# Opening of a float32 two-block transformer kernel: first loads over three queues, the first tile rounded in halves, TensorE's pieces reordered

## The chip, the cores and the metric

The kernel runs on one core of one Trainium2 chip. The metric is the device time of one launch in microseconds; of the kernel before there are three timed runs, and their median is 2533.41 us.

## The reference, cut to what matters

The function is two transformer blocks on 256 tokens (plus 16 meta tokens) of width 2048, all in float32. What the opening computes is the start of the first block: a normalisation with gain and the projection to keys, queries, values and gate.

```python
def rms_norm(x, g):
    xf = x.astype(jnp.float32)
    y = xf * lax.rsqrt(jnp.mean(xf * xf, axis=-1, keepdims=True) + NORM_EPS)
    return (y * g.astype(jnp.float32)).astype(x.dtype)
...
def diff_attn_layer(x, norm_g, w_in, w_out, ...):
    h = rms_norm(x, norm_g)
    q, k, v, gate = jnp.split(h @ w_in, 4, axis=-1)
    q = partial_rope(q.reshape(B, L, 2 * A_HEADS, A_HEAD_DIM), cos, sin)
    k = partial_rope(k.reshape(B, L, 2 * A_HEADS, A_HEAD_DIM), cos, sin)
...
```

After it come the attention of this layer, its output projection, a second layer with a sliding window, and a second block with three mixers and a feed-forward part. None of that is touched by the change.

## The kernel before, in words

All large products are matrix products of 128 x 128 weight pieces with tokens. Weights come from memory as tiles of 2048 x 128 numbers (391 tiles, each in two DMAs of 512 KB, "slots"); `raw` holds four slots, that is two tiles. A float32 product is made of three products of rounded numbers: weights are split into a high part `wh` (rounded by ScalarE, `round_weights`, L194 to L207) and a remainder `wl` (raw minus `wh`), tokens into `hh` and `hl`. A tile then needs 16 x 3 matmuls: `wh`x`hh`, `wh`x`hl`, `wl`x`hh`. In the main part the remainder is made by GpSimd (L3093), for the first two tiles by VectorE (L826). The row factor of the normalisation is multiplied in later, so the products can start before it is known.

Semaphores set the order: `raw_in[s]` counts landed slots of the even or the odd tile, `hi_done` the rounded tiles, `lo_done` the remainders by half tile, `tile_done` the finished tiles. SyncE's queue loads a slot again when the remainder of that slot is made (L3022, L3017).

The opening, in which everything below takes place:

- `xT` receives the tokens in four quarters of 544 KB (`x_in[k]`), `P` the parameters (125 KB, gains among them), `C` the constants (2032 KB). All are issued on SyncE's queue, in the order P, tokens 0, weights 0 and 1, tokens 1, 2, 3, weights 2 and 3, C (L3000 to L3013).
- ScalarE, `start_act` (L780): the high parts of token quarters 0, 2 and 3 (scaled by the gain, L788), the whole first tile (L204) after quarter 0, the second tile after quarter 3, then the squares of all tokens (L796).
- VectorE, `start_dve` (L800): `rest(k)` is the remainder of a token quarter (L811, four instructions); quarter 1's high part is VectorE's (L818). Order: rest 0, high 1, rest 1, 2, 3, then the four weight remainders of both tiles (L826), then the additions of the squares (L836, names a0, a1, a2, f1, s15), of which the last is what the row factor waits for.
- TensorE: 30 spins (matmuls of a constant, `spin`, L357) before anything has landed, then `start_pe` (L860): pieces of both tiles by `part` (L332), each piece of index 0 to 3 made of eight matmuls (high x high and high x remainder of four k), each of index 4 and 5 of eight with the weight remainder. Eleven more spins stand between the first pieces. Then, in `attn_a_pe` at the third tile, `factor_a.pe_sum` (the six small L354 records) adds the squares across partitions; it waits for the addition s15 and for C. Everything later on TensorE stands behind it.

Of the kernel before, what the change touches and what calls it, by code (L numbers as in the profile page):

```python
# [123 lines left out]
def build(nc, w, x, params, consts, lora, rows, out, spill):  # L124
    with ExitStack() as ctx:
# [67 lines left out]

        def round_weights(act, phase_name, t, i=0, per=0):  # L194
# [5 lines left out]
            act.wait_ge(raw_in[m % 2], 32 * (m // 2 + 1) + 16 * per * i)  # L200
# [525 lines left out]
        SI = phase("start", a="h0 h1 h2 h3 h4 h5 q0 q1 q2 q3 qs ns0 ns1",  # L726
# [53 lines left out]
        def start_act(act):  # L780
            A = SI["a"]
            act.wait_ge(eps_set, 7)
            nc.scalar.activation(st[:, 63:64], eps[:, 3:4], ACT.Square)
            act.wait_ge(p_in, 16)
            for n, k in enumerate((0, 2, 3)):
# [5 lines left out]
                if k == 0:  # L791
                    round_weights(act, "a", 0)
# [6 lines left out]
        def start_dve(dve):  # L799
# [60 lines left out]
        def start_pe(pe):  # L860
            V = SI["v"]
            for t, k in ((0, 0), (0, 1), (0, 2), (0, 3), (1, 0), (1, 1), (0, 4), (0, 5), (1, 2), (1, 3), (1, 4),
                         (1, 5)):
                if k < 4:
                    pe.wait_ge(V.sem, V.at(f"l{k}"))
                ins = part(pe, "a", t, k, ps[:, t, :], hh, hl, NT)
                if t == 0 and k < 3:
                    spin(3, og[:, 0, 0:128], (5, 3, 3)[k])
                if k == 5:
                    ins.then_inc(tile_done, 1)  # L870
# [1837 lines left out]
        def mix_act(act):  # L2708
# [290 lines left out]
        def _(sp):  # L2999
            def tokens(k):  # L3000
                sp.dma_start(xT[:, 4 * k:4 * k + 4, :], x[:, 4 * k:4 * k + 4, :]).then_inc(x_in[k], 16)

            def weights(s):
                sp.dma_start(raw[:, s, :, :].rearrange("p a b -> p (a b)"), w[:, s, :]).then_inc(raw_in[s // 2], 16)
            sp.dma_start(P[:, :], params).then_inc(p_in, 16)
            tokens(0)
            weights(0)
            weights(1)
# [285 lines left out]
```

## Time and profile before

| | |
|---|---|
| median of three runs | 2533.41 us (2533.29 to 2537.16) |
| the profiled execution's own time | 2534.15 us |
| its span | 2532.4 us |
| TensorE busy | 2501.7 us, 99% of the span |
| GpSimd busy | 1884.9 us, 74% |
| ScalarE busy | 1223.4 us, 48% |
| VectorE busy | 966.1 us, 38% |
| DMA | 426.43 MB, mean 168 GB/s |

The profiled execution is the one that all rows are read from. Its own time is 1.75 us above the span (what lies around the first and last instruction) and 0.74 us above the median. Times in rows are microseconds from the start of the span.

### The profile page before, as it was taken

How to read it: one execution, taken by the hardware profiler on the slowest of the kernel's cores; microseconds unless marked ns; L12 is line 12 of the kernel's file. 1: busy time of each engine (PE TensorE's matmuls, PEld its weight loads, DVE VectorE, ACT ScalarE, POOL GpSimd, SP SyncE). 2: the span in 40 equal slices, each digit the busy share in tenths (PEclk: the TensorE clock that was granted, in tenths of full speed). 3: DMA queues.
4: the chain of work that ended last, by engine and by line, in shares of the span. 5: the costliest groups of instructions: out<-in, count | busy, mean ns of one | idle time of the engine just before them, and what ended most of it. 6: DMA issues, size and time to landing. Idle time of an engine off the chain costs nothing.

```text
span 2532.4 us, 52588 instructions
## 1 busy us (share of the span) xinstructions
PE 2501.7 (99%) x21712; PEld 2368.9 (94%) x21712; DVE 966.1 (38%) x1504; ACT 1223.4 (48%) x1512; POOL 1884.9 (74%) x782
## 2 busy tenths in 40 slices
PE   9999999999999999999999999999999999999998
PEld 9999999999999999899999998999998998998986
DVE  6455454326555341226454553251551220210212
ACT  5544545565766555454435353445453443443443
POOL 4777777677666887676667675888698888888886
PEclk9999999999999999999999999999999999999999
DMA  6455555455444666455455454666566666666664
GB/s 237 143 157 150 159 158 155 147 166 156 146 150 135 182 188 202 149 166 158 141 151 153 139 158 127 178 205 195 156 191 178 181 206 190 185 183 192 185 189 150
DMA packets 119608, 426.43 MB, mean 168 GB/s; under 512 B 12784, under 2 KB 17008, under 8 KB 119152
## 3 DMA queue, kind: packets, MB, share of 16 engines
q1 hardware_dynamic: 114560, 416.58, 55.1%
q10 hardware_dynamic: 4848, 6.82, 0.8%
q8 instruction: 171, 2.80, 0.4%
q14 instruction: 29, 0.24, 0.0%
HBM read 419.15 MB, written 4.19 MB: 167 GB/s over the span
## 4 chain that ended last, share of the span: by engine, by line
PE 85%; issue 5%; POOL 5%; DVE 3%; ACT 1%; DMA 0%; POOLq 0%; SPq 0%; DVEq 0%; ACTq 0%
PE ps L354 14%; PE ps L225 14%; PE ps L223 14%; PE ps L232 14%; PE ps L246 5%; PE ps L256 5%; PE ps L248 5%; POOL wl L3093 5%; PE ps L2047 2%; PE ps L345 2%; PE ps L340 2%; PE ps L341 2%; PE ps L948 1%; PE ps L1939 1%; PE ps L1947 1%
## 5 line engine op out<-in xcount | busy, mean ns | idle before, releaser
L3093 POOL TENSOR_TENSOR wl<-raw,wh 128x1024 fp32r<-128x1024 f32 x776 | 1880.0, 2445 | 630.3 <-ACT wh L204 626.1
L204 ACT ACTIVATE wh<-raw 128x2048 fp32r<-128x2048 f32 x390 | 746.1, 1913 | 688.5 <-DMA raw<-weights 242.7
L223 PE MATMUL ps<-hh,wh 128*128 128x256 f32 (+1 forms) x2672 | 653.5, 284 | 0.8 <-ACT wh L204 0.7
L225 PE MATMUL ps<-hl,wh 128*128 128x256 f32 (+1 forms) x2672 | 651.0, 283 | 0.0
L223 PEld LDWEIGHTS ps<-hh,wh 128*128 128x128 f32 x2672 | 502.7, 188 | 5.8 <-issue 4.2
L225 PEld LDWEIGHTS ps<-hl,wh 128*128 128x128 f32 x2672 | 503.3, 188 | 0.2
L232 PE MATMUL ps<-hh,wl 128*128 128x256 f32 (+1 forms) x2672 | 347.7, 282 | 0.0
L232 PEld LDWEIGHTS ps<-hh,wl 128*128 128x128 f32 x2672 | 331.6, 188 | 0.5 <-POOL wl L3093 0.4
L354 PE MATMUL ps<-hh,wh 128*128 128x256 f32 x896 | 223.4, 289 | 1.8 <-DVE og L2025 1.8
L354 PE MATMUL ps<-hl,wh 128*128 128x256 f32 x896 | 216.0, 281 | 0.0
L246 PE MATMUL ps<-wh,gh 128*128 128x512 f32 x512 | 203.0, 397 | 0.0
L248 PE MATMUL ps<-wh,gl 128*128 128x512 f32 x512 | 202.1, 395 | 0.0
L354 PEld LDWEIGHTS ps<-hh,wh 128*128 128x128 f32 x896 | 168.8, 188 | 8.4 <-issue 3.7
L354 PEld LDWEIGHTS ps<-hl,wh 128*128 128x128 f32 x896 | 169.2, 189 | 1.0 <-issue 1.0
L340 PE MATMUL ps<-hh,wh 128*128 128x272 f32 (+1 forms) x560 | 139.4, 286 | 0.3 <-ACT wh L204 0.3
L341 PE MATMUL ps<-hl,wh 128*128 128x272 f32 (+1 forms) x560 | 138.8, 285 | 0.0
L256 PE MATMUL ps<-wl,gh 128*128 128x512 f32 x512 | 129.9, 395 | 0.0
L354 PE MATMUL ps<-hh,wl 128*128 128x256 f32 x896 | 119.3, 285 | 0.0
L256 PEld LDWEIGHTS ps<-wl,gh 128*128 128x128 f32 x512 | 96.1, 188 | 23.4
L248 PEld LDWEIGHTS ps<-wh,gl 128*128 128x128 f32 x512 | 96.2, 188 | 22.9
L246 PEld LDWEIGHTS ps<-wh,gh 128*128 128x128 f32 x512 | 96.1, 188 | 22.6
L2947 DVE SCALAR_TENSOR_TENSOR arena<-ps,arena 128x256 f32<-128x256 f32 x64 | 27.1, 424 | 226.8 <-ACT arena L2858 226.8
(487 smaller groups left out, 3660.6 us busy)
## 6 DMA issues: line engine op xcount, KB each, us to landing
raw<-weights SPq DMA_DIRECT2D x782, 512.0 KB, 3.6
xT<-tokens SPq DMA_DIRECT2D x4, 544.0 KB, 7.5
spill<-xT ACTq DMA_DIRECT2D x1, 2048.0 KB, 13.5
xT<-spill ACTq DMA_DIRECT2D x1, 2048.0 KB, 8.9
out<-arena SPq DMA_DIRECT2D x4, 512.0 KB, 3.2
C<-consts SPq DMA_DIRECT2D x1, 2032.0 KB, 15.0
arena<-lora ACTq DMA_DIRECT2D x4, 384.0 KB, 3.1
arena<-rows ACTq DMA_DIRECT2D x1, 1024.0 KB, 5.0
```

What stands on the lines that cost most here:

```text
L204: nc.scalar.activation(wh[:, m % 2, :, :].rearrange("p a b -> p (a b)"), raw[:, 2 * (m % 2):2 * (m % 2) + 2, :, :].rearrange("p a b c -> p ...
L223: nc.tensor.matmul(acc[0:m, 0:n], wh[:, slot, kt, 0:m], rh[:, kt, 0:n], start=(kt == kts[0]), stop=False)
L225: nc.tensor.matmul(acc[0:m, 0:n], wh[:, slot, kt, 0:m], rl[:, kt, 0:n], start=False, stop=False)
L232: ins = nc.tensor.matmul(acc[0:m, 0:n], wl[:, slot, kt, 0:m], rh[:, kt, 0:n], start=False, stop=(kt == kts[-1]))
L246: nc.tensor.matmul(acc, rh[:, 4 * k + j, tokens], high[:, j, :], start=(k == 0 and j == 0), stop=False)
L248: nc.tensor.matmul(acc, rl[:, 4 * k + j, tokens], high[:, j, :], start=False, stop=False)
L256: ins = nc.tensor.matmul(acc, rh[:, 4 * k + j, tokens], low[:, j, :], start=False, stop=(k == 3 and j == 3))
L340: nc.tensor.matmul(acc[:, 0:n], wh[:, slot, kt, :], rh[:, kt, 0:n], start=(kt == 0), stop=False)
L341: ins = nc.tensor.matmul(acc[:, 0:n], wh[:, slot, kt, :], rl[:, kt, 0:n], start=False, stop=False)
L345: ins = nc.tensor.matmul(acc[:, 0:n], wl[:, slot, kt, :], rh[:, kt, 0:n], start=False, stop=(kt == 15))
L354: return nc.tensor.matmul(o, lhsT, rhs, start=start, stop=stop)
L3093: nc.gpsimd.tensor_tensor(wl[:, s // 2, h, :], raw[:, s, :, :], wh[:, s // 2, h, :].bitcast(F32), ALU.subtract)\
```

## The change

The first loads are issued from three queues: ScalarE's own queue takes tokens 0, 1, 2, the first half of the second weight tile, and C; SyncE's takes weights 0, 1, tokens 3, weights 3; GpSimd's takes P. The two halves of the first weight tile get a semaphore each (`first_in`), and ScalarE rounds them one by one. VectorE makes the two remainders of the first tile right behind the high part of quarter 1, ahead of rest 1 to 3. `start_pe` is written out in pieces of four matmuls (`high`, `token_rest`, `weight_rest`) with spins between, ten instead of eleven, and the spins at the very start are 20 instead of 30. The matmuls of the two tiles are the same 96.

```diff
+        def landed(m):
+            return 32 * (m // 2 + m % 2)
...
-            act.wait_ge(raw_in[m % 2], 32 * (m // 2 + 1) + 16 * per * i)
+            act.wait_ge(raw_in[m % 2], landed(m) + 16 * per * i)
...
         def start_act(act):
             A = SI["a"]
+            for k in range(3):
+                load_tokens(act, k)
+            load_weights(act, 2, raw_in[1])
+            act.dma_start(C[:, :], consts).then_inc(cp_in, 16)
             act.wait_ge(eps_set, 7)
...
                 if k == 0:
-                    round_weights(act, "a", 0)
+                    act.wait_ge(first_in[0], 16)
+                    nc.scalar.activation(wh[:, 0, 0:8, :], raw[:, 0, :, :], ACT.Copy).then_inc(A.sem, A.step("half"))
+                    act.wait_ge(first_in[1], 16)
+                    nc.scalar.activation(wh[:, 0, 8:16, :], raw[:, 1, :, :], ACT.Copy).then_inc(hi_done, 1)
             round_weights(act, "a", 1)
...
             ins.then_inc(V.sem, V.step("hi"))
+            dve.wait_ge(A.sem, A.at("half"))
+            remainder(0)
+            dve.wait_ge(hi_done, 1)
+            remainder(1)
             rest(1)
             rest(2)
             rest(3)
-            for s in range(4):
-                h = slice(8 * (s % 2), 8 * (s % 2) + 8)
-                dve.wait_ge(hi_done, s // 2 + 1)
-                nc.vector.tensor_tensor(wl[:, s // 2, h, :], raw[:, s, :, :], wh[:, s // 2, h, :].bitcast(F32),
-                                        ALU.subtract)\
-                    .then_inc(lo_done, 1)
+            dve.wait_ge(hi_done, 2)
+            remainder(2)
+            remainder(3)
...
+            pe.wait_ge(A.sem, A.at("half"))
+            high(0, 0)
+            pe.wait_ge(V.sem, V.at("l0"))
+            token_rest(0, 0)
+            pe.wait_ge(V.sem, V.at("hi"))
+            high(0, 1)
+            spin(3, og[:, 0, 0:128], 4)
+            pe.wait_ge(lo_done, 1)
+            weight_rest(0, 0)
+            weight_rest(0, 1)
+            spin(3, og[:, 0, 0:128], 3)
+            pe.wait_ge(hi_done, 1)
+            pe.wait_ge(A.sem, A.at("h3"))
+            high(0, 2)
+            pe.wait_ge(lo_done, 2)
+            weight_rest(0, 2)
+            spin(3, og[:, 0, 0:128], 2)
+            pe.wait_ge(A.sem, A.at("h5"))
+            high(0, 3)
+            weight_rest(0, 3)
+            spin(3, og[:, 0, 0:128], 1)
+            pe.wait_ge(V.sem, V.at("l1"))
+            token_rest(0, 1)
+            pe.wait_ge(hi_done, 2)
+            for k in range(4):
+                high(1, k)
+            token_rest(1, 0)
+            token_rest(1, 1)
+            pe.wait_ge(V.sem, V.at("l2"))
+            token_rest(0, 2)
+            pe.wait_ge(V.sem, V.at("l3"))
+            token_rest(0, 3).then_inc(tile_done, 1)
+            token_rest(1, 2)
+            token_rest(1, 3)
+            pe.wait_ge(lo_done, 3)
+            weight_rest(1, 0)
+            weight_rest(1, 1)
+            pe.wait_ge(lo_done, 4)
+            weight_rest(1, 2)
+            weight_rest(1, 3).then_inc(tile_done, 1)
...
+            load_weights(sp, 0, first_in[0])
+            load_weights(sp, 1, first_in[1])
+            load_tokens(sp, 3)
+            load_weights(sp, 3, raw_in[1])
...
             pe.wait_ge(eps_set, 7)
-            spin(3, og[:, 0, 0:128], 30)
+            spin(3, og[:, 0, 0:128], 20)
...
+            pool.dma_start(P[:, :], params).then_inc(p_in, 16)
             pool.wait_ge(lo_done, 4)
```

TensorE from its first instruction, before (L340 and L341 are the matmuls of `part`, L359 the spins; `start_v` counts VectorE's steps of the opening):

```order
L359 MATMUL ps<-og 128x128 x29
L340 MATMUL ps<-hh,wh 128x272 [waits hi_done,start_v]
L341 MATMUL ps<-hl,wh 128x272
L340 MATMUL ps<-hh,wh 128x272
...
L359 MATMUL ps<-og 128x128 x5
L340 MATMUL ps<-hh,wh 128x272 [waits start_v]
```

and in the change (L891 is `high`, L895 `token_rest`, L901 `weight_rest`, L370 the spins, `start_a` ScalarE's steps):

```order
L370 MATMUL ps<-og 128x128 x19
L891 MATMUL ps<-hh,wh 128x272 [waits start_a]
L891 MATMUL ps<-hh,wh 128x272 x3
L895 MATMUL ps<-hl,wh 128x272 [waits start_v]
L895 MATMUL ps<-hl,wh 128x272 x3
L891 MATMUL ps<-hh,wh 128x272 [waits start_v]
L891 MATMUL ps<-hh,wh 128x272 x3
L370 MATMUL ps<-og 128x128 x4
L901 MATMUL ps<-hh,wl 128x272 [waits lo_done]
L901 MATMUL ps<-hh,wl 128x272 x7
```

The first matmuls now wait for half of the rounded tile instead of the whole and the token remainder, and the first products with a weight remainder stand ahead of token quarters 2 and 3.

VectorE from its first token remainder, before (L811 token remainders, L818 the high part of quarter 1, L826 weight remainders, L836 squares):

```order
L811 SCALAR_TENSOR_TENSOR hl<-xT,P,hh 128x272 [waits start_a]
L811 SCALAR_TENSOR_TENSOR hl<-xT,P,hh 128x272
...
L818 TENSOR_SCALAR hh<-xT,P 128x272 [waits x_in1]
L818 TENSOR_SCALAR hh<-xT,P 128x272 x3
L811 SCALAR_TENSOR_TENSOR hl<-xT,P,hh 128x272 [waits start_v]
...
L826 TENSOR_TENSOR wl<-raw,wh 128x1024 [waits hi_done] x4
L836 TENSOR_TENSOR arena<-arena 128x1088 [waits start_a] x2
```

and in the change (the same work as L829, L836, L841 and L861):

```order
L829 SCALAR_TENSOR_TENSOR hl<-xT,P,hh 128x272 [waits start_a]
L829 SCALAR_TENSOR_TENSOR hl<-xT,P,hh 128x272
...
L836 TENSOR_SCALAR hh<-xT,P 128x272 [waits x_in1]
L836 TENSOR_SCALAR hh<-xT,P 128x272 x3
L841 TENSOR_TENSOR wl<-raw,wh 128x1024 [waits start_a]
L841 TENSOR_TENSOR wl<-raw,wh 128x1024 [waits hi_done]
L829 SCALAR_TENSOR_TENSOR hl<-xT,P,hh 128x272 [waits start_v]
...
L841 TENSOR_TENSOR wl<-raw,wh 128x1024 [waits hi_done]
L841 TENSOR_TENSOR wl<-raw,wh 128x1024
L861 TENSOR_TENSOR arena<-arena 128x1088 [waits start_a] x2
```

Two of the four weight remainders moved ahead of rest 1 to 3; the number of VectorE's instructions up to the squares is the same.

## Rows read from the trace of the kernel before

**Rows 1.** The page, part 4: the chain that ended last, shares by engine

```profile
PE 85%; issue 5%; POOL 5%; DVE 3%; ACT 1%; DMA 0%; POOLq 0%; SPq 0%; DVEq 0%; ACTq 0%
```

**Rows 2.** The chain of waits, 0 to 100 us: start, duration, what

```profile
2.61 7.05 DMA xT<-tokens
...
25.59 0.71 PE ps L354 x6
...
37.74 2.00 PE ps L345 x16
```

**Rows 3.** Timeline of VectorE, 0 to 80 us: start, duration, what, [idle before, releaser]

```profile
2.94 0.23 DVE L766 TENSOR_TENSOR st<-P 128x1 f32<-128x1 f32 x2
6.86 1.74 DVE L811 SCALAR_TENSOR_TENSOR hl<-xT,P,hh 128x272 fp32r<-128x272 f32 x4 [3.69 <-ACT hh L788]
9.68 1.18 DVE L818 TENSOR_SCALAR hh<-xT,P 128x272 fp32r<-128x272 f32 x4 [1.08 <-DMA xT<-tokens]
10.89 5.04 DVE L811 SCALAR_TENSOR_TENSOR hl<-xT,P,hh 128x272 fp32r<-128x272 f32 x12
15.85 4.62 DVE L826 TENSOR_TENSOR wl<-raw,wh 128x1024 fp32r<-128x1024 f32 x4
20.39 5.05 DVE L836 TENSOR_TENSOR arena<-arena 128x1088 f32<-128x1088 f32 x5
```

**Rows 4.** Timeline of ScalarE, 0 to 80 us, the same columns

```profile
5.89 1.76 ACT L788 ACTIVATE hh<-xT,P 128x272 fp32r<-128x272 f32 x4 [3.65 <-DMA xT<-tokens]
8.37 1.91 ACT L204 ACTIVATE wh<-raw 128x2048 fp32r<-128x2048 f32 x1 [0.72 <-DMA raw<-weights]
10.98 3.42 ACT L788 ACTIVATE hh<-xT,P 128x272 fp32r<-128x272 f32 x8 [0.69 <-DMA xT<-tokens]
14.84 1.92 ACT L204 ACTIVATE wh<-raw 128x2048 fp32r<-128x2048 f32 x1 [0.44 <-DMA raw<-weights]
16.65 4.11 ACT L796 ACTIVATE arena<-xT 128x1088 f32<-128x1088 f32 x4
...
23.06 1.92 ACT L204 ACTIVATE wh<-raw 128x2048 fp32r<-128x2048 f32 x1 [1.26 <-DMA raw<-weights]
```

**Rows 5.** Timeline of SyncE's queue, 0 to 75 us: issues

```profile
0.75 0.39 SPq L3005 DMA_DIRECT2D P<-params  x1
1.20 0.42 SPq L3001 DMA_DIRECT2D xT<-tokens  x1
```

**Rows 6.** Windows: stretch, length, busy by engine, clock, DMA share, GB/s (last)

```profile
2.50:3.50 1.00, 1.00 (x7) 1.00 (x7) 0.61 (x5) 0.00 (x0) 0.00 (x0) 1.00 0.87 187
...
5.89:10.43 4.54, 4.23 (x38) 4.07 (x38) 2.49 (x7) 3.67 (x5) 0.00 (x0) 1.00 1.02 421
```

**Rows 7.** Tile raw, 962.7 to 969.8 (beside the spill) and 977 to 1000 us

```profile
DMA to landing us min/median/max: 6.4/6.8/7.3
...
DMA to landing us min/median/max: 3.5/3.7/3.9
```

**Rows 8.** Timeline of TensorE, 0 to 75 us (a spin has two records)

```profile
11.52 1.28 PE L359 MATMUL ps<-og 128*128 128x128 f32 x10
12.68 0.39 PE L340 MATMUL ps<-hh,wh 128*128 128x272 f32 x1
...
23.16 2.16 PE L345 MATMUL ps<-hh,wl 128*128 128x272 f32 x16
```

**Rows 9.** Line L359, 1 to 7.7 us: durations ns, first and last start us

```profile
L359 PE MATMUL ps<-og x40: 274/275/581, 1.4 to 7.6; 128*128 128x128 f32 x40
```

**Rows 10.** TensorE's waits of the whole span, and two windows (columns as rows 6)

```profile
PE ps L1316 <- DVE arena L1440: 1.9, 1, 1.9
PE ps L354 <- DVE arena L1163: 1.8, 1, 1.8
...
459.00:463.00 4.00, 4.00 (x22) 4.00 (x21) 3.46 (x5) 0.43 (x1) 0.89 (x1) 0.57 0.74 239
...
592.00:596.00 4.00, 4.00 (x36) 4.00 (x35) 2.08 (x8) 2.00 (x9) 3.28 (x2) 1.00 0.58 185
```

More of the change, by code:

```diff
@@ L184, in build @@
         eps_set = sem("eps_set")
+        first_in = [sem(f"first_in{s}") for s in range(2)]
         def phase(name, **steps):
@@ L192, in done, with load_tokens, load_weights @@
             return FIRST[phase_name] + t + 1 + per * i
+        def landed(m):
+            return 32 * (m // 2 + m % 2)
+        def load_tokens(eng, k):
+            eng.dma_start(xT[:, 4 * k:4 * k + 4, :], x[:, 4 * k:4 * k + 4, :]).then_inc(x_in[k], 16)
+        def load_weights(eng, s, landed_):
+            eng.dma_start(raw[:, s, :, :].rearrange("p a b -> p (a b)"), w[:, s, :]).then_inc(landed_, 16)
         def round_weights(act, phase_name, t, i=0, per=0):
@@ L723, in dve_early @@
                 early.dve(eng, 15)
-        SI = phase("start", a="h0 h1 h2 h3 h4 h5 q0 q1 q2 q3 qs ns0 ns1",
+        SI = phase("start", a="h0 h1 half h2 h3 h4 h5 q0 q1 q2 q3 qs ns0 ns1",
                    v=f"l0 hi l1 l2 l3 a0 a1 a2 f1 s{KT - 1} rs ck cm sk sm")
@@ L819, in start_dve, with remainder @@
             ins.then_inc(V.sem, V.step("hi"))
+            def remainder(s):
+                h = slice(8 * (s % 2), 8 * (s % 2) + 8)
+                nc.vector.tensor_tensor(wl[:, s // 2, h, :], raw[:, s, :, :], wh[:, s // 2, h, :].bitcast(F32),
+                                        ALU.subtract)\
+                    .then_inc(lo_done, 1)
+            dve.wait_ge(A.sem, A.at("half"))
+            remainder(0)
+            dve.wait_ge(hi_done, 1)
+            remainder(1)
             rest(1)
@@ L860, in start_pe @@
         def start_pe(pe):
[L861 to L870, printed above, removed]
+            A, V = SI["a"], SI["v"]
@@ new lines, in start_pe, with high, token_rest @@
+            accs = ps[:, 0, 0:NT], ps[:, 1, 0:NT]
+            def high(t, k):
+                for kt in range(4 * k, 4 * k + 4):
+                    nc.tensor.matmul(accs[t], wh[:, t, kt, :], hh[:, kt, :], start=(kt == 0), stop=False)
+            def token_rest(t, k):
+                for kt in range(4 * k, 4 * k + 4):
+                    ins = nc.tensor.matmul(accs[t], wh[:, t, kt, :], hl[:, kt, :], start=False,
+                                           stop=(t == 0 and kt == 15))
+                return ins
@@ new lines, in weight_rest @@
+            def weight_rest(t, k):
+                for kt in range(4 * k, 4 * k + 4):
+                    ins = nc.tensor.matmul(accs[t], wl[:, t, kt, :], hh[:, kt, :], start=False,
+                                           stop=(t == 1 and kt == 15))
+                return ins
+            pe.wait_ge(A.sem, A.at("half"))
[5 more added lines that the diff above has]
+            spin(3, og[:, 0, 0:128], 4)
@@ L2999, in _ @@
         def _(sp):
[L3000 to L3008, printed above, removed]
-            for k in range(1, 4):
-                tokens(k)
-            weights(2)
-            weights(3)
-            sp.dma_start(C[:, :], consts).then_inc(cp_in, 16)
+            load_weights(sp, 0, first_in[0])
+            load_weights(sp, 1, first_in[1])
+            load_tokens(sp, 3)
+            load_weights(sp, 3, raw_in[1])
             def load(n, slot):
```

2 lines of the change are left out of this document (1 added, 1 removed).

## The prediction

> **What bounds the kernel now.** The page comes first: TensorE holds 85% of the chain that ended last [rows 1], so the program is a TensorE program, and an edit of the opening counts only by how much earlier TensorE gets through it. The chain of waits says what holds TensorE there [rows 2]. It begins with a transfer of tokens (2.61 us, 7.05 us long), goes over VectorE, and comes to TensorE at 25.59 us, at the six small matmuls that sum the squares. So the end of the opening is not its 96 matmuls but VectorE's additions of the squares. VectorE's timeline shows why [rows 3]: it starts at 6.86, and after one idle of 1.08 us (high part of quarter 1, waiting for its tokens) it never stops until 25.44. Its work, by the starts of its groups, is 1.74 + 1.21 (9.68 to 10.89) + 4.96 (to 15.85) + 4.54 (to 20.39) + 5.05 = 17.50 us, and 6.86 + 17.50 + 1.08 = 25.44. TensorE is close behind: its last matmul of the opening ends at 23.16 + 2.16 = 25.32 [rows 8], the wait after it is 0.27. Two chains thus end together, and the change has to shorten both.
>
> What feeds them is the memory. Tokens 0 are there for ScalarE at 5.89, the first weight tile at 8.37, tokens 1 at 9.68, tokens 2 at 10.98, the last of the second tile at 14.84 [rows 3, 4]. Between 5.89 and 14.84 three token quarters (544 KB) and four weight slots (512 KB) land. At the 421 GB/s of the stretch 5.89 to 10.43 [rows 6] that is 3 x 1.32 + 4 x 1.245 = 8.95 us, exactly the distance. The DMA engines are full from the first tokens on, and only the first moments are not: 187 GB/s from 2.5 to 3.5 us [rows 6].
>
> **The change, part by part.**
>
> *Three queues.* Tokens 0 and weights 0 are now issued together at about 0.75 us, where the first issue stands now, instead of tokens at 1.20 [rows 5]. They then share the engines. The rows show such sharing: while ScalarE's queue moved the 2 MB spill, a weight load took 6.8 us instead of 3.7 [rows 7]. I therefore take pairs that land together: tokens 0 with weights 0, tokens 1 with weights 1, tokens 2 with 3, weights 2 with 3. Tokens 0 alone end at 5.89, that is 1.32 us after their stream's origin of 4.57. The origin moves up by 0.45 to 4.12; the pair needs 1.32 + 1.245 = 2.57; P's 125 KB add 0.30: 6.99. The weak start can give back part of it: 1 us at 187 instead of 421 GB/s is 0.56 us. Bounds for the first landing are 5.44 (0.45 earlier, nothing shared) and 6.99; I take 6.6, near the shared end, since the spill rows show sharing. Then tokens 1 and weights 1 at 9.2, tokens 2 and 3 at 11.8, the last weights at 14.3. So the first tokens come 0.7 us later than now, the first tile's halves at 6.6 and 9.2 instead of a whole at 8.37, the end of the bytes 0.5 us earlier.
>
> The five issues cost ScalarE some 5 x 0.45 = 2.3 us (the distance of two issues [rows 5]) ahead of its table load; it is idle until 5.89 now with 3.65 us of that pure waiting [rows 4], which covers them. If the cover were gone the rest would be paid on the first high part. C lies behind weights 2: 2.08 MB beside the next tile's 1.05 MB take at most 7.4 us after 14.3, that is 21.7, before the sum needs it.
>
> *P from GpSimd's queue.* No row shows a transfer from it. From below: P lands as now, VectorE reads it at 2.94 [rows 3]. From above: VectorE's start-up work is over at 2.94, and the first tokens take 4.7 us from issue to use (1.20 to 5.89): 7.6. I take the lower half, under 6.6, at no cost, because P is the smallest transfer and is nearest to its own row; the other end is rival B, where P costs 0.6 us more than now.
>
> The Trainium skill, SBUF — State Buffer, section "SBUF: two separate sides", speaks against this edit: a transfer issued from GpSimd's queue has its descriptors written by GpSimd itself, and GpSimd is locked out while VectorE runs in certain fast modes. By that rule the sum would be the one of rival B, +0.6 instead of -0.4. No row of this trace shows such a transfer, so it neither agrees nor disagrees.
>
> *ScalarE.* Four high parts take 1.7 us (8 in 3.42 [rows 4]): 6.6 to 8.3; half 0 of the tile (half of 1.91) to 9.25; half 1 to 10.25; quarters 2 and 3 from 11.8 to 15.2; second tile 15.2 to 17.1 (now 16.76, so 0.35 later); squares to 21.2.
>
> *VectorE.* It starts 0.97 after ScalarE's first high part (5.89 to 6.86), at 7.57. Rest 0 to 9.31; high 1 at once, since tokens 1 are there at 9.2: the idle of 1.08 us is gone. Remainders 0 and 1 need 9.25 and 10.25 and run 10.5 to 12.8; rest 1 to 14.45; rests 2 and 3 (ready at 13.6 and 15.2) to 17.8; remainders 2 and 3 to 20.05; squares a0 to 21.3, a1 needs ScalarE's 21.2 and does not wait. The same 17.50 us without a gap: 7.57 + 17.50 = 25.07, and 0.15 to the sum: **25.2 instead of 25.59**. So putting the remainders early costs nothing and fills the hole, but it cannot shorten the chain below VectorE's total.
>
> *TensorE.* A matmul goes each 0.125 us (16 in 2.00 [rows 2]), a spin takes 0.23 (five from 11.52 to 12.68 [rows 8]). First piece at 9.25 instead of 10.43. Until the second tile is rounded (17.1) it has 40 matmuls, 5.0 us, and ten spins, 2.3 us: 7.3 of 7.85 us, so it arrives in time. After 17.1 stand 56 matmuls, 7.0 us: 24.1 (now 64 after 17.14, 25.32 with the tail). The token remainders (17.8) and weight remainders (20.05) are ready before their pieces. It is a full microsecond faster than now, and waits 1.1 us for VectorE's squares. That is where this part's gain is lost. The spin that falls away between the pieces is inside this; the ten that fall away at the start delayed nothing.
>
> Behind the sum everything is TensorE's own work or moves with it. The third tile's rounding, now at 23.06 after a wait of 1.26 for its load [rows 4], comes earlier, because its slots are free at 11.7 and 12.8; ScalarE has it done before 25.2 as now. It was no wait of TensorE, so nothing is gained.
>
> Sum: 25.2 - 25.6 = -0.4 us. Against the profiled execution's 2534.15 that is 2533.75; this execution stands 0.74 above the median 2533.41, so the **forecast for the median is 2533.0 us**. About 0.2%, 5.1 us, is what a measurement of this kernel can tell from no change; the forecast is far inside.
>
> **Rivals.**
>
> *A, the first tokens are not delayed.* If the weak start is filled (187 GB/s [rows 6]) and tokens 0 land at 5.7, VectorE could end at 5.7 + 0.97 + 17.50 = 24.2, and TensorE's 24.0 is as late; the sum starts at about 24.3: -1.3 us, 2532.1. For it speaks the low rate at the start, against it the spill rows.
>
> *B, slower: P late from GpSimd's queue.* Both the first high part and VectorE's first instruction need P. It decides from the point where P lands after tokens 0 (6.6); each microsecond beyond is a microsecond of VectorE's gapless chain. Break-even is 7.0. At the upper bound 7.6 the sum starts at 26.2, +0.6: 2534.0. As a mechanism of this kernel: P's transfer starts only when VectorE's start-up work is over at 2.94, beside the two full queues. It is the rule of the Trainium skill named above. To be 5 us slower P would have to land at 12.
>
> *C, the clock falls in the gap of the spins.* 20 spins end at 7.6 + 0.3 = 7.9 (40 records [rows 9]), and TensorE then idles 1.35 us until 9.25; now it has 0.3. After an idle of 1.8 us at L354 the granted clock was 0.57 on the mean of 459 to 463, that is 3.4 of 4 us at the lower level (1.2 GHz instead of 2.4); after 1.9 us at L1316 it stayed 1.00 [rows 10]. From 9.25 to 17.1 the engine has 0.55 us of slack. If 3.4 us run at half speed here too, 1.7 us are lost, 1.2 beyond the slack: second tile from 18.3, end 25.3, sum at 25.4: -0.2, 2533.2. It decides only above 1.7 us of loss.
>
> *D, the change only shifts TensorE's later phase* so that the fall at 459 goes away, or another gap gets one: 1.7 us either way, 2531.3 or 2534.7.
>
> **How the numbers follow.** Forecast as worked out (0.4 +- 0.5): 0.5. A 0.17, B 0.13, C 0.08, D 0.12. With B's part of P after 12 us at 0.03 and an unseen cost of the third queue at 0.01, slower by over 0.2% has 0.04. Faster by over 0.2% would need 5.1 us; the first landing at 5.44 and VectorE's 17.50 leave at most 1.5, with D 3.2: 0.02 for what I don't see. Within 0.2%: 0.94. The range goes from A with D (2532.1 - 1.7 = 2530.4) to B with D (2534.0 + 1.7 = 2535.7); the three runs before already spread to 2537.16, which a median mostly leaves out.
>
> **What would show it.** Right: VectorE's first remainder at 7.4 to 7.8, no idle before the high part of quarter 1 over 0.2, then none before 25 us; the six small matmuls at 24.9 to 25.4, TensorE idle about 1 us before them; ScalarE's half at 8.1 to 8.4; weights 3 there at 14.1 to 14.6. Wrong: ScalarE's first high part before 6.0 (A), or released by P (B); half a clock between 8 and 15 us (C); or the sum not at the end of VectorE's squares but of a load of C.

## The result, and the profile after

The change runs in **2538.67 us** (median of 22 runs), the kernel before in 2534.89 (22 runs beside them); the ratio is 1.0013, with a 95% interval of 1.0007 to 1.0019. That is 3.3 us slower, somewhere between 1.8 and 4.8 (the medians differ by 3.8). One run on either side was slow (2690.44 and 7096.19 us); ratios and means, here and below, leave such runs out. The forecast was 2533.0, between 2530.4 and 2535.7: the time lies outside the range and the sign is wrong. By the bound of the prediction (0.2%, 5.1 us) it still counts as no change, but 22 runs on either side tell more than that bound does. The profiled execution of the change took 2540.34 us (span 2538.5), 6.2 more than the one before (2534.15, span 2532.4).

The chain of waits, 0 to 40 us, shows where the opening went (columns: start, duration, what):

```profile
1.25 6.21 DMA P<-params
7.48 0.94 ACT hh L803 x2
8.44 1.74 DVE hl L829 x4
...
20.77 2.42 DVE arena L861 x2
23.21 1.30 DVE arena L861
24.53 0.74 DVE arena L861
25.29 2.48 DVE arena L861
27.77 0.14 issue
27.90 0.71 PE ps L365 x6
```

The sum of the squares, at 25.59 before [rows 2] and forecast at 25.2, stands at 27.90. Two entries are new. The chain begins with the load of P, which lands at 7.46; and its last link, one addition of VectorE, takes 2.48 us. That is the smallest addition of the five, 128x272 out of a sum of 1088 columns. VectorE's timeline, 0 to 30 us (start, duration, what, [idle before, releaser]):

```profile
7.48 0.23 DVE L777 TENSOR_TENSOR st<-P 128x1 f32<-128x1 f32 x2 [4.57 <-DMA P<-params]
8.44 1.74 DVE L829 SCALAR_TENSOR_TENSOR hl<-xT,P,hh 128x272 fp32r<-128x272 f32 x4 [0.73 <-ACT hh L803]
10.10 1.17 DVE L836 TENSOR_SCALAR hh<-xT,P 128x272 fp32r<-128x272 f32 x4
11.18 2.35 DVE L841 TENSOR_TENSOR wl<-raw,wh 128x1024 fp32r<-128x1024 f32 x2
13.45 5.04 DVE L829 SCALAR_TENSOR_TENSOR hl<-xT,P,hh 128x272 fp32r<-128x272 f32 x12
18.40 2.36 DVE L841 TENSOR_TENSOR wl<-raw,wh 128x1024 fp32r<-128x1024 f32 x2
20.67 7.08 DVE L861 TENSOR_TENSOR arena<-arena 128x1088 f32<-128x1088 f32 x5
```

The idle of 1.08 us before the high part of quarter 1 is gone, and VectorE does not stop between 8.44 and 27.75. But its five additions, 5.05 us before [rows 3], last 7.08. Line L861 alone, 20 to 28 us, in the view of one line's instructions (min/median/max ns, first and last start), and the same line before, L836, 20 to 26 us:

```profile
L861 DVE TENSOR_TENSOR arena<-arena x5: 726/1295/2465, 20.7 to 25.3; 128x1088 f32<-128x1088 f32 x3, 128x544 f32<-128x544 f32 x1, 128x272 f32<-128x272 f32 x1
```

```profile
L836 DVE TENSOR_TENSOR arena<-arena x5: 444/1285/1293, 20.4 to 25.0; 128x1088 f32<-128x1088 f32 x3, 128x544 f32<-128x544 f32 x1, 128x272 f32<-128x272 f32 x1
```

So the last one, the step `s15`, went from 444 to 2465 ns. What differs beside it is GpSimd. Its timeline after, 0 to 30 us, and 24.5 to 25.5 us:

```profile
1.25 0.70 POOL L3158 DMA_DIRECT2D P<-params  x1 [0.79 <-POOLq L3350]
24.67 5.31 POOL L3155 TENSOR_TENSOR wl<-raw,wh 128x1024 fp32r<-128x1024 f32 x2 [22.72 <-ACT wh L215]
...
24.67 2.79 POOL L3155 TENSOR_TENSOR wl<-raw,wh 128x1024 fp32r<-128x1024 f32 x1 [22.72 <-ACT wh L215]
```

and before:

```profile
25.06 7.30 POOL L3093 TENSOR_TENSOR wl<-raw,wh 128x1024 fp32r<-128x1024 f32 x3 [24.61 <-ACT wh L204]
```

GpSimd's first subtraction (the remainder of the third weight tile) is released by ScalarE's rounding of that tile. Before, it began at 25.06, when `s15` (start 25.00) was already running. Now it begins at 24.67, and `s15`, released at 25.29, ends at 27.75, 0.3 us after GpSimd's subtraction does. ScalarE's timeline shows why GpSimd is earlier, and why VectorE starts later:

```profile
7.48 1.76 ACT L803 ACTIVATE hh<-xT,P 128x272 fp32r<-128x272 f32 x4 [2.33 <-DMA P<-params]
9.14 1.04 ACT L808 ACTIVATE wh<-raw 128x1024 fp32r<-128x1024 f32 x1
...
15.00 1.90 ACT L215 ACTIVATE wh<-raw 128x2048 fp32r<-128x2048 f32 x1
...
22.67 1.92 ACT L215 ACTIVATE wh<-raw 128x2048 fp32r<-128x2048 f32 x1 [0.33 <-DMA raw<-weights]
```

The third tile is rounded from 22.67 instead of 23.06 [rows 4]: VectorE's early remainders freed its slots, and its last load was issued at 13.71 instead of 18.38 and landed at 22.64 instead of 23.04. And the first high part waits until 7.48 for P; the tokens, in the trace, are there at 6.02.

TensorE's timeline and two windows (columns as in [rows 6]: stretch, length, busy by engine, granted clock, DMA share, GB/s):

```profile
10.23 0.76 PE L891 MATMUL ps<-hh,wh 128*128 128x272 f32 x4 [2.27 <-ACT wh L808]
...
22.68 2.16 PE L901 MATMUL ps<-hh,wl 128*128 128x272 f32 x16
27.90 0.71 PE L365 MATMUL ps<-C,arena 128*128 128x2 f32 x6 [3.07 <-DVE arena L861]
```

```profile
10.00:15.00 5.00, 4.77 (x38) 4.73 (x39) 5.00 (x11) 4.45 (x10) 0.00 (x0) 1.00 1.06 441
28.00:32.00 4.00, 4.00 (x23) 3.96 (x24) 0.51 (x3) 2.96 (x6) 2.88 (x2) 0.64 0.66 169
```

TensorE ends its 96 matmuls at 24.84, half a microsecond earlier than before (25.32), idles 3.07 us instead of 0.27, and then has 0.64 of its clock from 28 to 32 us: from 29.1 to 32.6 it runs at the lower of its two levels (1.2 GHz instead of 2.4). That stretch costs 1.5 us: the next matmuls of the row factor (L365 again) come 6.28 us after the sum, before they came 4.77 after. With the sum 2.31 later, 3.8 of the 6.2 us are placed. The rest comes with further falls of the clock. VectorE's instructions from the sum on are the same 1455 in both traces, and their starts can be compared one by one. The fall at 462.6 has its like in the execution before, at 459.1, and changes nothing; over the one at 595.8 the difference grows from 3.8 to 5.3 us, over the one at 831.3 to 6.2, and 6.2 it is at the end.

### The profile page after: what moved, and what is told of

Its sections match the earlier page's. It is cut to its first block, busy times and chain, and to the rows that moved or that the text cites. A ratio compares the mean times of both kernels' runs of the same rounds, so it can differ in the third digit from the quotient of the medians.

```text
span 2538.5 us, 52544 instructions
## 1 busy us (share of the span) xinstructions
PE 2503.7 (99%) x21690; PEld 2370.3 (93%) x21690; DVE 972.9 (38%) x1504; ACT 1222.8 (48%) x1513; POOL 1885.9 (74%) x783
## 4 chain that ended last, share of the span: by engine, by line
PE 79%; POOL 8%; issue 7%; DVE 4%; ACT 1%; DMA 1%; POOLq 0%; DVEq 0%; ACTq 0%; SPq 0%
PE ps L365 14%; PE ps L236 12%; PE ps L234 12%; PE ps L243 12%; POOL wl L3155 8%; PE ps L257 5%; PE ps L267 5%; PE ps L259 5%; PE ps L2120 2%; PE ps L356 1%; PE ps L352 1%; PE ps L351 1%; PE ps L1021 1%; PE ps L2014 1%; PE ps L2012 1%
## 5 line engine op out<-in xcount | busy, mean ns | idle before, releaser
L243 PEld LDWEIGHTS ps<-hh,wl 128*128 128x128 f32 x2672 | 331.5, 188 | 0.5 <-POOL wl L3155 0.4
L365 PE MATMUL ps<-hh,wh 128*128 128x256 f32 x896 | 223.2, 289 | 1.8 <-DVE og L2098 1.8
L365 PE MATMUL ps<-hl,wh 128*128 128x256 f32 x896 | 215.8, 281 | 0.0
L365 PEld LDWEIGHTS ps<-hh,wh 128*128 128x128 f32 x896 | 168.8, 188 | 8.4 <-issue 4.1
L365 PEld LDWEIGHTS ps<-hl,wh 128*128 128x128 f32 x896 | 169.3, 189 | 1.0 <-issue 1.0
L351 PE MATMUL ps<-hh,wh 128*128 128x272 f32 (+1 forms) x528 | 132.2, 288 | 0.0
L352 PE MATMUL ps<-hl,wh 128*128 128x272 f32 (+1 forms) x528 | 131.9, 287 | 0.0
L365 PE MATMUL ps<-hh,wl 128*128 128x256 f32 x896 | 119.3, 285 | 0.0
L267 PEld LDWEIGHTS ps<-wl,gh 128*128 128x128 f32 x512 | 96.1, 188 | 23.4
L365 PEld LDWEIGHTS ps<-hh,wl 128*128 128x128 f32 x896 | 109.8, 188 | 3.5 <-issue 1.9
```

The lines of the kernel that those rows point to most:

```text
L243: ins = nc.tensor.matmul(acc[0:m, 0:n], wl[:, slot, kt, 0:m], rh[:, kt, 0:n], start=False, stop=(kt == kts[-1]))
L267: ins = nc.tensor.matmul(acc, rh[:, 4 * k + j, tokens], low[:, j, :], start=False, stop=(k == 3 and j == 3))
L351: nc.tensor.matmul(acc[:, 0:n], wh[:, slot, kt, :], rh[:, kt, 0:n], start=(kt == 0), stop=False)
L352: ins = nc.tensor.matmul(acc[:, 0:n], wh[:, slot, kt, :], rl[:, kt, 0:n], start=False, stop=False)
L365: return nc.tensor.matmul(o, lhsT, rhs, start=start, stop=stop)
```

## The experiments

"Fall" below is a stretch of some 3.4 us at half clock. Differences in us are between the means of the timed runs of a kernel and of the one before it ran beside, with their standard error; the change itself has +3.9 +- 0.5 by that reckoning. The profile of a kernel is one of its executions, and not always a typical one.

**1. GpSimd held until the last addition is done.** The change, with one more wait on GpSimd:

```diff
             pool.wait_ge(lo_done, 4)
+            pool.wait_ge(SI["v"].sem, SI["v"].at(f"s{KT - 1}"))
```

> The change, with one wait more: GpSimd's first weight remainder also waits for VectorE's last addition of squares (s15). Theory: in the change this addition lasts 2.47 us instead of 0.44 because GpSimd's 128x1024 subtraction, which reads SBUF, began at 24.67 before it and holds it up. Then here it takes 0.44 again, starts at about 25.3, the six small matmuls stand at 25.9 instead of 27.9, TensorE's idle before them is 1.1 instead of 3.1 us and the half clock from 29.1 to 32.6 is gone: 2.0 + 1.7 = 3.7 us less than the change, about the time of before or up to 0.5 above. Rival (the loads that land in that time or the additions' place slow VectorE): the addition stays at 2.4 us and the time within 0.5 of the change. Rival (P's lateness is all): the same.

Measured: ratio to before 1.0001 (0.9992 to 1.001), -0.1 +- 0.5 us. VectorE's and TensorE's timelines:

```profile
25.33 0.44 DVE L861 TENSOR_TENSOR arena<-arena 128x272 f32<-128x272 f32 x1
...
25.92 0.71 PE L365 MATMUL ps<-C,arena 128*128 128x2 f32 x6 [0.99 <-DVE arena L861]
```

`s15` takes 440 ns again and the sum is at 25.92; TensorE idles 0.99 us instead of 3.07, and no fall follows. The one wait takes away the loss. The sum moved by 2.0 us and the time by 4.0 +- 0.7; the fall behind the sum, 1.5 us where it comes, can cover most of the rest. What is left of the edit in the sum is +0.3 (25.92 against 25.59): P's lateness, less the idle of 1.08 us that is gone.

**2. P first on SyncE's queue instead of GpSimd's.** The change, with:

```diff
+            sp.dma_start(P[:, :], params).then_inc(p_in, 16)
             load_weights(sp, 0, first_in[0])
...
-            pool.dma_start(P[:, :], params).then_inc(p_in, 16)
```

> The change, with P issued first on SyncE's queue and not on GpSimd's. P then lands at 3 us instead of 7.45, tokens 0 at about 6.1, VectorE starts at 7.1 instead of 8.4 but waits for tokens 1 (9.1), so that its squares start at 19.8 instead of 20.7 and s15 at 24.4 instead of 25.3. GpSimd's first remainder starts at 23.8 to 24.7. Theory of the collision: if GpSimd starts first, s15 still lasts up to 2.5 us and the small matmuls stand at 26 to 27; if not, they stand at 25.0 and the time is 0.6 below before. Rival (P's lateness is all): 25.0 in any case.

Measured: 1.0016 (1.0007 to 1.0025). P is there at 4.56 and VectorE starts at 5.94, 2.5 us earlier than in the change, and yet the sum stands at 28.62. ScalarE's timeline and the DMA queues, 13 to 18 us (packets, MB, share of the engines; q10 is ScalarE's queue, q1 SyncE's):

```profile
18.03 1.91 ACT L215 ACTIVATE wh<-raw 128x2048 fp32r<-128x2048 f32 x1 [3.87 <-DMA raw<-weights]
```

```profile
q10 hardware_dynamic: 109, 1.77, 82.6%
q1 hardware_dynamic: 105, 0.36, 17.9%
```

The last slot of the second weight tile (weights 3, last on SyncE's queue) lands at 18.0 instead of 13.6, beside C. From the rows, a packet of q10 has 16 KB on the mean and one of q1 3.4 KB: C goes in rows of some 16 KB beside 4 KB rows of weights, nearly packet for packet (109 and 105), and so takes 83% of the bytes. SyncE's queue, with P ahead of its loads, had brought tokens 3 only at 12.35 and still had weights 3 to do when C came up on the other queue at 12.96 (in the change weights 3 were there before C's turn), and paid 4 us for it. The edit moved one cost into another. This execution also has a fall in the opening, behind TensorE's idle of 3.8 us for the second tile (window 20 to 23.4 us, the last three numbers clock, DMA share and GB/s):

```profile
20.00:23.40 3.40, 3.40 (x15) 3.40 (x16) 3.40 (x3) 3.40 (x4) 0.00 (x0) 0.50 0.41 114
```

VectorE's last addition ended at 27.83, so without the fall the sum would have stood at about 28.0, an estimate; the fall put 0.6 us on top.

**3. Both edits.**

> Both edits: P first on SyncE's queue, and GpSimd's first remainder behind s15. Every theory that has the late P and the collision as the two causes: s15 at 24.4 for 0.44 us, small matmuls at 25.0, no half clock before 40 us, the opening 0.6 us shorter than before: 0.4 to 0.8 below before, 3 to 4.5 below the change. A rival by which the new order of TensorE's pieces or the three queues cost time by themselves: small matmuls at 25.6 or later.

Measured: 1.0012 (1.0003 to 1.0021). Weights 3 at 18.6, `s15` takes 442 ns and ends at 28.41, and the sum stands at 29.87, after TensorE's own work. TensorE had 0.50 of its clock from 18.7 to 25.5 us, behind an idle of 4.1: a fall of twice the usual length, to which the last 1.3 us of the sum belong, by the same estimate. The forecast failed for the reason of experiment 2.

**4. P on GpSimd's queue alone, in the kernel before.**

```diff
-            sp.dma_start(P[:, :], params).then_inc(p_in, 16)
...
+            pool.dma_start(P[:, :], params).then_inc(p_in, 16)
```

> The kernel before, with P alone moved to GpSimd's queue; nothing else. P should land 6.2 us after its issue as in the change if that is the queue's own latency, at 7.4, or at about 5 if in the change the two full queues delayed it. At 7.4: ScalarE's first high part at 7.5 instead of 5.9, VectorE's first remainder at 8.4, no idle before quarter 1's high part, s15 from 25.5 instead of 25.0. GpSimd starts its first remainder at 25.06 as before: by the theory of the collision s15 then lasts 2 us and more and the small matmuls stand at 27.5 to 28, 2.2 us later, with the half clock behind them: 2 to 4 us above before. Without a collision: 26.1, 0.5 us above before.

Measured: 0.9994 (0.9985 to 1.0003), -0.8 +- 0.5 us, where 2 to 4 us more than before were expected. ScalarE's timeline:

```profile
6.30 1.77 ACT L788 ACTIVATE hh<-xT,P 128x272 fp32r<-128x272 f32 x4 [4.05 <-DMA P<-params]
```

P took 5.0 us, from its issue at 1.25 to 6.28, with one full queue beside it; in the change it took 6.2, with two. Here tokens 0, first on SyncE's queue, are already there at 4.58, and P still ends at nearly the time at which tokens did before (5.89). GpSimd starts its remainder at 24.85, `s15` at 24.41: the order is kept and the sum is at 25.00. So P from that queue is not bad in itself; the 125 KB are slow, and cost what they end behind the tokens.

**5. C behind weights 3.** Experiment 3, with C moved from ScalarE's queue to the end of SyncE's:

```diff
-            act.dma_start(C[:, :], consts).then_inc(cp_in, 16)
...
             load_weights(sp, 3, raw_in[1])
+            sp.dma_start(C[:, :], consts).then_inc(cp_in, 16)
```

> Run e3_both with C moved from the end of ScalarE's queue to the end of SyncE's, behind weights 3. In e2 and e3 weights 3 landed at 18.0 and 18.6 instead of 13.6: they stood one place further back on SyncE's queue, beside C, whose rows are 16 KB against 4 KB. Theory (the queues take turns by row, so that C gets four parts of five): here weights 3 land at 14.0 to 14.5, the second tile is rounded at 16, s15 ends at 24.4, the small matmuls stand at 24.5, 1.1 before those of the kernel before, no half clock in the opening: 0.7 to 1.3 us below before, 4 to 5 below the change. Rival (SyncE's fourth transfer is late for another reason, such as P ahead of it): weights 3 again at 18, time again 4 above before.

Measured: 0.9999 (0.999 to 1.0008), -0.7 +- 0.5 us. ScalarE's, VectorE's and TensorE's timelines:

```profile
14.09 1.90 ACT L215 ACTIVATE wh<-raw 128x2048 fp32r<-128x2048 f32 x1
...
5.83 1.74 DVE L828 SCALAR_TENSOR_TENSOR hl<-xT,P,hh 128x272 fp32r<-128x272 f32 x4 [1.14 <-ACT hh L802]
...
24.48 0.71 PE L365 MATMUL ps<-C,arena 128*128 128x2 f32 x6 [1.17 <-DVE arena L860]
```

Weights 3 are there by 13.8 and the sum stands at 24.48, 1.1 us before that of the old kernel. TensorE is idle 1.17 us ahead of it, and a fall begins at 25.9. In this execution that takes 1.5 us, more than the 1.1 gained; in the timed runs the gain is 0.7 +- 0.5.

**6. The idle before the sum filled.** The change, with 12 more spins (useless matmuls) behind TensorE's last piece:

```diff
+                                spin(3, og[:, 0, 0:128], 12)
```

> The change with 12 spins more on TensorE ahead of the sum of the squares, in its idle of 3.1 us (12 x 0.23 = 2.8 us). Theory (the half clock from 29.1 to 32.6 follows from this idle): small matmuls still at 27.9 to 28, VectorE's addition still 2.5 us, the half clock gone, 1.7 us below the change. Rival (the fall has another cause): the fall stays, the time is that of the change or longer.

Measured: 1.0014 (1.0005 to 1.0023), +4.2 +- 0.8 us: no gain. In the profile TensorE idles 0.39 us before the sum (27.82) instead of 3.07, no fall follows the sum, but there are falls at 461.0, 594.2 and 829.7. Experiment 10 shows what the spins cost besides.

**7. The collision made in the kernel before.** Two kernels, each with one instruction more on GpSimd when VectorE has finished the step `a2`, 0.6 to 0.7 us ahead of `s15`. The instruction computes nothing that is needed. In the first it reads two tiles and writes unused memory, in the second it only fills that memory:

```diff
+            pool.wait_ge(SI["v"].sem, SI["v"].at("a2"))
+            nc.gpsimd.tensor_tensor(og[:, 8:12, 0:256], xT[:, 0:4, 0:256], hh[:, 0:4, 0:256].bitcast(F32), ALU.subtract)
```

```diff
+            pool.wait_ge(SI["v"].sem, SI["v"].at("a2"))
+            nc.gpsimd.memset(og[:, 8:12, 0:256], 0.0)
```

> The kernel before, with one useless 128x1024 subtraction on GpSimd that reads two tensors and starts when VectorE's addition a2 ends (24.2 us). Theory (an addition of VectorE with two inputs waits until GpSimd's instruction ends): the 128x544 addition behind a2 starts at the same moment and may go first; s15 starts at 25.0 and ends only when GpSimd ends, 24.3 + 2.4 = 26.7: it lasts 1.5 to 2.5 us instead of 0.44. If GpSimd gets in first, the 128x544 addition has it instead. Rival (what slowed VectorE in the change was the traffic of landing loads): all additions as in before.

> The same with a fill of the same size on GpSimd, which reads nothing. If only GpSimd's reads hold VectorE's two-input additions up, s15 takes 0.44 us beside it; if any GpSimd instruction does, it lasts until the fill ends.

Measured, a single execution each: 2537.6 and 2534.36 us. The instruction of GpSimd and `s15`, first with the read:

```profile
24.05 2.81 POOL L3098 TENSOR_TENSOR og<-xT,hh 128x1024 f32<-128x1024 f32 x1 [23.60 <-DVE arena L836]
...
24.69 2.47 DVE L836 TENSOR_TENSOR arena<-arena 128x272 f32<-128x272 f32 x1
```

and with the fill:

```profile
23.89 0.96 POOL L3098 MEMSET og<- 128x1024 f32 x1 [23.44 <-DVE arena L836]
...
24.56 0.44 DVE L836 TENSOR_TENSOR arena<-arena 128x272 f32<-128x272 f32 x1
```

The old kernel now has the 2.47 us of the change, and its sum at 27.31. `s15` ends 0.3 us behind GpSimd's instruction (24.05 + 2.81 = 26.86), as in the change. The fill, which shares 0.3 us with `s15`, does not lengthen it; had `s15` ended 0.3 us behind the fill too, it would have taken 0.6 us, so this half of the test rests on a small difference. The Trainium skill, SBUF — State Buffer, section "SBUF: two separate sides", says it as a rule: a VectorE operation with two inputs in SBUF and a GpSimd operation that reads SBUF share a pair of ports, and the one that starts first keeps it for its whole instruction. The three traces (the change and these two) agree.

**8. All loads on SyncE's queue in the old order**, with TensorE's pieces, the halves, the early remainders and the hold of experiment 1 kept:

```diff
-            for k in range(3):
-                load_tokens(act, k)
-            load_weights(act, 2, raw_in[1])
-            act.dma_start(C[:, :], consts).then_inc(cp_in, 16)
...
+            sp.dma_start(P[:, :], params).then_inc(p_in, 16)
+            load_tokens(sp, 0)
...
+            for k in range(1, 4):
+                load_tokens(sp, k)
+            load_weights(sp, 2, raw_in[1])
+            sp.dma_start(C[:, :], consts).then_inc(cp_in, 16)
```

> Run e1_hold (the change, GpSimd's first remainder held back behind s15) with all first loads on SyncE's queue in the order of the kernel before. It keeps the halves, VectorE's new order and TensorE's pieces, and takes the three queues away. Theory (VectorE's chain of 17.5 us from the first tokens sets the sum, and TensorE's new order gains nothing): tokens 0 at 5.1 to 5.8, VectorE from 6.2 to 6.9 with the idle before quarter 1, s15 ending at 24.9 to 25.5, small matmuls at 25.1 to 25.6 as in before, TensorE idle 1.2 us before them instead of 0.3; time within 0.7 of before. Rival (the order of the pieces is what gains): small matmuls before 24.8.

Measured: 0.9998 (0.9989 to 1.0007). VectorE's timeline:

```profile
10.10 1.17 DVE L832 TENSOR_SCALAR hh<-xT,P 128x272 fp32r<-128x272 f32 x4 [2.28 <-DMA xT<-tokens]
```

VectorE starts at 6.08, then waits 2.28 us for tokens 1, which the single queue brings behind both weight slots. The start gained is lost at once. The squares end at 25.74, and the sum is at 26.31, after TensorE's own work, with a fall at 11.6 in this execution. The halves and the new orders of VectorE's and TensorE's work, without the three queues, are worth nothing that can be measured (-0.5 +- 0.7 us).

**9. Everything together.** Experiment 5 with 4 spins before the sum:

```diff
+                                spin(3, og[:, 0, 0:128], 4)
```

> Run e5_c_last with 4 spins more ahead of the sum, in TensorE's idle of 1.2 us. If that idle brings the half clock seen at 25.9 in e5: small matmuls still at 24.5 to 24.7, no fall before 40 us, the stretch from the sum to the wait near 456 us 430.3 instead of 431.8 us long; the time 0.5 to 1.5 below e5, 1 to 2 below before. Rival (falls come by chance and the spins change nothing that can be measured): the time of e5.

Measured: **2532.97 us, ratio 0.9988 (0.9978 to 0.9997)**, -2.2 +- 0.7 us. It beats both kernels, with the upper end of the interval close to 1, and as the best of twelve timings. TensorE's timeline:

```profile
23.09 1.05 PE L370 MATMUL ps<-og 128*128 128x128 f32 x8
24.35 0.71 PE L365 MATMUL ps<-C,arena 128*128 128x2 f32 x6 [0.21 <-DVE arena L860]
```

The sum at 24.35 is 1.24 us before that of the old kernel, and no fall follows it. (The profiled execution took 2536.74 us, the longest of those counted, with falls at 457.3, 590.5 and 826.0.)

**10. How far the falls explain the rest.** Five runs more, since experiment 6 had spoken against the clock as a part of the loss: the change and experiment 6 again in a single execution, then both timed beside each other, and experiment 6 with 30 spins at the very start instead of 20, so that the early idle is filled too.

> The change once more, unchanged, for its clock. If the idle of 3.1 us before the sum always brings the fall, the clock is half again between 28 and 33 us; the falls at the waits near 460, 594 and 830 us may differ, since they differ between all profiles so far. VectorE's last addition 2.4 to 2.5 us again.

> Run e6_spins once more, unchanged, for its clock: with TensorE's idle before the sum filled, no fall between 28 and 33 us; the later ones may differ.

> The change unchanged, timed beside the next two on the same chip: 3.3 to 3.9 above before; small matmuls at 27.8 to 27.9, fall of the clock behind them.

> Run e6_spins again, timed beside the change. Theory (the fall behind the sum is worth the 1.5 us by which the stretch to 456 us is longer): 1 to 1.5 below a3_timed. Rival (falls move elsewhere, to the idle of 2.3 us before the first matmuls, as at 11.2 us in e6_again, or to the later waits): no lower than a3_timed.

> Run e6_spins with 30 spins at the start as in before, so that both idles of TensorE in the opening (8.0 to 10.2 and before the sum) are filled. Small matmuls at 27.8, no fall before 40 us in any case. Theory (the opening's own 2.3 us and the falls in the opening are all): 2.0 to 2.7 above before, 1 to 1.5 below a3_timed. Rival (something behind the opening costs as well): still 3.3 or more above before.

| kernel | sum at | last addition, ns | falls at | timed, us to before |
|---|---|---|---|---|
| the change, first | 27.90 | 2465 | 29.1, 462.6, 595.8, 831.3 | +3.9 +- 0.5 |
| again, single execution | 27.79 | 2464 | 29.7, 592.9 | (2538.2) |
| again, timed | 26.42 | 445 | 11.4, 458.6, 591.7 | +3.4 +- 0.8 |
| 12 spins, first | 27.82 | 2471 | 461.0, 594.2, 829.7 | +4.2 +- 0.8 |
| again, single execution | 28.88 | 444 | 11.2, 461.7, 594.8, 830.3 | (2540.36) |
| again, timed | 29.03 | 442 | 11.4, 462.0, 595.1, 830.6 | +2.4 +- 0.8 |
| 12 spins and 30 at the start | 28.00 | 2472 | none | +3.4 +- 0.8 |

The ratios of the three timed beside each other are 1.0016 (1.0006 to 1.0025), 1.0004 (0.9996 to 1.0013) and 1.0015 (1.0007 to 1.0024). Three things follow. First, an idle of TensorE was followed by a fall in some executions of a kernel and not in others: the early idle (2.27 us in the first profile of the change, 2.71 in the third, against 1.35 forecast) in one of three, the idle before the sum in the two that had it. In the third profile the fall at 11.4 made TensorE's first tile late. The third tile's weights had landed at 22.64, as in the first profile, but ScalarE copies the first tile's results (L1067) before it rounds the third, and they came at 23.59. GpSimd came at 25.94, after `s15`. The timelines of ScalarE, VectorE and GpSimd and the window 10 to 15 us:

```profile
23.59 0.18 ACT L1067 ACTIVATE arena<-ps 128x16 f32<-128x16 f32 x1 [2.60 <-PE ps L895]
...
23.94 1.92 ACT L215 ACTIVATE wh<-raw 128x2048 fp32r<-128x2048 f32 x1
...
25.43 0.45 DVE L861 TENSOR_TENSOR arena<-arena 128x272 f32<-128x272 f32 x1
...
25.94 2.38 POOL L3155 TENSOR_TENSOR wl<-raw,wh 128x1024 fp32r<-128x1024 f32 x1 [23.99 <-ACT wh L215]
```

```profile
10.00:15.00 5.00, 4.63 (x24) 4.59 (x25) 5.00 (x11) 4.50 (x10) 0.00 (x0) 0.66 1.08 448
```

A fall had cured the collision; this execution (2535.83 us) is the fastest of its kernel's 12. The change thus does not collide in every execution, and the two later profiles of the 12 spins, with their falls at 11.2 and 11.4, do not either.

Second, the 12 spins are not free. Where nothing collides TensorE has no idle for them to fill, and they hold the sum back themselves (TensorE's timeline, the second profile of the 12 spins):

```profile
26.20 2.84 PE L370 MATMUL ps<-og 128*128 128x128 f32 x24
28.88 0.64 PE L365 MATMUL ps<-C,arena 128*128 128x2 f32 x6
```

Its sum is at 28.88 and that of the third at 29.03, where the change without the spins had 26.42. So experiment 6 is no clean test of what the fall behind the sum costs. At the next matmuls of the row factor its three profiles are 2.2, 3.2 and 3.4 us behind the kernel before, and those of the change 3.8, 3.7 and 0.8: 2.9 and 2.8 on the mean.

Third, the kernel with both idles filled has a profile without any fall and with the span of the kernel before (2532.4), although its sum is at 28.00, and yet is timed at +3.4 +- 0.8 us. That profile (2534.17 us, clock 0.999 on the mean) is the fastest of its 12 executions; the other eleven have 0.996 or 0.997. This mean clock is known for every timed execution, and a fall of 3.4 us lowers it by 0.0007 (1.7 of 2535 us). Beside each other the kernel before has 0.9970 on the mean of its runs, the change 0.9962, the 12 spins 0.9972, the 12 and 30 spins 0.9967 (standard errors 0.0001 to 0.0003). So the change has about one fall more in an execution than the kernel before, which is the one that each of its three profiles has before 40 us, and the 12 spins have hardly any more. That is an estimate: the figures are rounded to 0.001, and the low clock at either end of the program, which varies by some us, is in them too.

## Why the prediction was wrong

By its own steps:

*What bounds the opening: right.* VectorE's additions end it in the change too, and TensorE waits for them.

*Shared queues: right.* Tokens 0 and weights 0 landed at 6.0 and 5.8 (forecast 6.6), tokens 1 and weights 1 at 9.07 and 8.72 (9.2), tokens 2 and 3 at 11.7 and 11.3 (11.8), weights 2 and 3 at 14.1 and 13.6 (14.3). C was there at 20.9 (bound 21.7). Adding the bytes and dividing by one rate was good enough; the weak start gave back what it could.

*P at no cost: wrong, and by enough to turn the sign.* It landed at 7.46, near the upper bound of 7.6, not in the lower half. VectorE began at 8.44 instead of 7.57. Rival B had the mechanism and priced a landing at 7.6 at +0.6 in the sum; at 7.46, without the collision, it is +0.3 (25.92 in experiment 1) instead of the forecast -0.4. Choosing the lower half "because P is the smallest transfer" had no row behind it. The page of the Trainium skill named there speaks of descriptors that GpSimd must write and can't while VectorE holds it out; P's issue took GpSimd 0.70 us (1.25 to 1.95) and its transfer stretched with the number of full queues beside it, 5.0 with one and 6.2 with two. So the traces show contention with the queues, and no run tells whether the rule has a part in it.

*VectorE's 17.5 us without a gap: right up to its last link.* From 8.44 it reaches `s15` at 25.29, 16.85 us, forecast 17.05. This last link lasted 2.47 us instead of 0.44.

*TensorE done at 24.1 and idle 1.1 us: nearly right.* It was done at 24.84, and the idle is 0.99 where the collision is taken away.

*"Behind the sum everything is TensorE's own work or moves with it ... It was no wait of TensorE, so nothing is gained": this is the step that failed.* It saw that the third tile's rounding would come earlier and asked only who gains. It did not follow the rounding to GpSimd, whose first subtraction waits for it, and from there to VectorE. The rows were at hand: GpSimd's start at 25.06 and `s15`'s at 25.00, 0.06 us apart in the right order, in a kernel where I forecast that VectorE's chain would move by 0.4, and named no time for the rounding. Experiment 1 takes the collision out of the change (sum 27.90 to 25.92, time +3.9 to -0.1), experiment 7 puts it into the kernel before (sum 25.59 to 27.31). None of the four rivals had it, and it alone is worth 2.0 us of the sum.

*Rival C, the clock: half right.* The early idle was 2.3 us in the first profile, longer than the 1.35 forecast, because P's lateness is in it, and a fall followed it in one profile of three. The fall behind the sum was foreseen by nobody: it comes with an idle of 3.07 that the collision made. The price of a fall here, 1.5 us, was forecast at 1.7 by its lost columns. Rival D, falls later on that come and go, is seen from execution to execution of one kernel (one to four of them), and so shifts a single profile more than a median.

*The account of the loss.* Where the collision comes the sum is 2.2 to 2.3 us later, 2.0 of it by the collision (experiments 1 and 7), and the fall behind the sum costs 1.5 us more; two of the three profiles of the change are so. The third has an early fall, no collision, and a sum 0.8 us later. Up to the next matmuls of the row factor that makes 2.8 us on the mean of the three, against the timed +3.9 +- 0.5 and +3.4 +- 0.8. What makes up the rest, about 1 us, stays open. Three profiles are few for such a mean, and executions differ behind the opening too: by the later falls, and between 840 and 2400 us, where no trace has one, by a gain of up to 0.7 us on the kernel before or a loss of up to 2.9 (experiment 4), and no run tells why.

## What to carry to other kernels

Follow an instruction that becomes earlier as far as one that becomes later: through everything it releases, on each engine, to what runs beside it there. Where a GpSimd operation that reads SBUF starts a hair behind a VectorE operation with two inputs, the order is worth a whole GpSimd instruction, and a wait that fixes it costs nothing if GpSimd is not the bound. And when loads go to several queues, look at the size of their rows: a big load with long rows belongs behind the last small one that is urgent, on the same queue.

## What the runs showed that I had not expected

- VectorE's 128x272 addition took 2.46 to 2.47 us in the five traces (of four kernels) in which a 128x1024 subtraction of GpSimd had begun 0.3 to 0.7 us before it, and 0.44 us in the other twelve; a fill on GpSimd did not hold it up.
- Beside rows of some 16 KB, rows of 4 KB got 17% of the bytes from 13 to 18 us, and the last 512 KB came 4 us later (18.0 against 13.6; 13.8 with the long rows behind them). The Trainium skill, DMA: Bandwidth & Descriptors, section "Queues, rings and completion order", says that each DMA engine takes turns between queues packet by packet; the trace of experiment 2 agrees (109 packets against 105), and adds that the share of the bytes then goes by the size of the rows.
- 125 KB on GpSimd's queue took 5.0 us beside one full queue and 6.2 beside two.
- Falls of the clock, each 3.4 us at half speed (once 6.8) and 0.9 to 1.5 us of time in the traces of the two kernels, came one to four times in the profiled executions of these kernels, once (clock 0.999 on the mean) not at all. They followed idles of 1.2 us (experiment 5) as well as of 3.1, and not each time.
